# A hybrid attention and gMLP layer on 8 cores: inputs laid out per partition, another start, another order around the spatial gate

### Which function is being tuned?

```python
def reference(x, w_in, b_in, attn_sinks, gmlp_ln_g, gmlp_ln_b, gmlp_w_s, gmlp_b_s,
              w_branch_attn, w_branch_gmlp, w_out, ln1_g, ln1_b, w_up, w_down, ln2_g, ln2_b):
    for l in range(DEPTH):
        mixed = token_mixer(x, w_in[l], b_in[l], attn_sinks[l], gmlp_ln_g[l], gmlp_ln_b[l],
                            gmlp_w_s[l], gmlp_b_s[l], w_branch_attn[l], w_branch_gmlp[l], w_out[l])
        x = layer_norm(DEEPNORM_ALPHA * x + mixed, ln1_g[l], ln1_b[l])
        x = layer_norm(DEEPNORM_ALPHA * x + squared_relu_mlp(x, w_up[l], w_down[l]), ln2_g[l], ln2_b[l])
    return x

def token_mixer(x, w_in, b_in, sinks, g_ln_g, g_ln_b, g_w_s, g_b_s, w_br_a, w_br_g, w_out):
    h = jnp.einsum('bsd,de->bse', x, w_in) + b_in
    q, k, v, z, gate_a, gate_g = jnp.split(h, offs, axis=-1)
...
    y_a = sliding_window_attention(q, k, v, sinks) @ w_br_a                          # (B,S,D)
    y_g = chunked_spatial_gating(jax.nn.gelu(z), g_ln_g, g_ln_b, g_w_s, g_b_s) @ w_br_g  # (B,S,D)
    mix = jax.nn.sigmoid(gate_a) * y_a + jax.nn.sigmoid(gate_g) * y_g
    return mix @ w_out

def chunked_spatial_gating(z, ln_g, ln_b, w_s, b_s):
...
    u, v = jnp.split(z, 2, axis=-1)
    v = layer_norm(v, ln_g, ln_b)
    vc = v.reshape(B, nc, CHUNK, GMLP_GROUPS, GMLP_GROUP_DIM)
    w = jnp.where(causal[None], w_s, jnp.zeros((), w_s.dtype))        # (G, C, C)
    mixed = jnp.einsum('gts,bnsgd->bntgd', w, vc) + b_s.T[None, None, :, :, None]
    return u * mixed.reshape(B, S, GMLP_WIDTH)

def squared_relu_mlp(x, w_up, w_down):
    return jnp.square(jax.nn.relu(x @ w_up)) @ w_down
```

### What does the change do?

The host lays out every weight chunk and every half of x so that each partition's data is contiguous in memory, in the order of the stream, and each chunk becomes one transfer. At the start only the first quarter (two of eight k tiles) of x and of the first weights is loaded in float32 and cast on chip; the other three quarters of each come through GpSimd's casting transfers, which no longer wait for a cast. A small activation loads the gelu table at the start. The column of biases is loaded third; the row of zv's biases is loaded after the second quarter's products. The spatial gate's constants are prepared at the beginning of `rest` instead of its end. The spatial gate takes its PSUM banks from 6 and 7, and the other products from zu on use 0 to 5 until attention sets its own. All four copies of each k product go to ScalarE, where two were VectorE's. The scheduler looks 16 instead of 10 operations ahead on TensorE. The tile of x is now split into three contiguous parts; index changes that only follow from this are left out of the diff below.

```diff
@@ -92,7 +92,7 @@
 
     def schedule(self):
 
-        look = {"pe": 10, "act": 8, "dve": 12, "pool": 6, "sp": 3}
+        look = {"pe": 16, "act": 8, "dve": 12, "pool": 6, "sp": 3}
         seen_after = {"pe": 0.3, "act": 0.2, "dve": 0.15, "pool": 0.2, "sp": 0.2}
         left = {e: list(self.ops[e]) for e in ENGS}
         order = {e: [] for e in ENGS}
...
@@ -236,14 +236,11 @@
     def din(name, shape):
         return nc.dram_tensor(name, list(shape), F32, kind="ExternalInput").ap()
 
-    xT_d = din("xT", [D, TOK + 128])
+    NW = 33
+    xt_d = din("xt", [2 * NG, 128, 4096])
+    xh_d = din("xh", [NG, 128, 1024])
+    wst_d = din("wst", [NW, 128, 4096])
     x_d = din("x", [TOK, D])
-    w_in_d = din("w_in", [D, IN_W])
-    w_bra_d = din("w_bra", [D, D])
-    w_brg_d = din("w_brg", [D, D])
-    w_out_d = din("w_out", [D, D])
-    w_up_d = din("w_up", [D, DFF])
-    w_down_d = din("w_down", [DFF, D])
     bcol_d = din("bcol", [128, 52])
     brow_d = din("brow", [128, 256])
     bzv_d = din("bzv", [128, 1024])
...
@@ -347,6 +338,12 @@
         def set_banks(banks):
             pool["banks"] = banks
             pool["i"] = 0
+
+        spb = {"i": 0}
+
+        def sbank():
+            spb["i"] ^= 1
+            return 6 + spb["i"]
 
         def bank():
             b = pool["banks"][pool["i"] % len(pool["banks"])]
...
@@ -414,43 +411,27 @@
             return timed(P.op("pe", f, reads=R, writes=W), 8 * 0.216 * width(out) / 512)
 
 
-        def cols(view, c0):
-            return lambda e, s: [e.dma_start(out=s[:, :].rearrange("p (k n) -> p k n", k=8), in_=view[:, :, c0:c0 + 512])], 1
-
-        def pair(vA, cA, vB, cB):
-            def f(e, s):
-                dA = s[:, 0:2048].rearrange("p (k n) -> p k n", k=8)
-                dB = s[:, 2048:4096].rearrange("p (k n) -> p k n", k=8)
-                return [e.dma_start(out=dA, in_=vA[:, :, cA:cA + 256]), e.dma_start(out=dB, in_=vB[:, :, cB:cB + 256])]
-            return f, 2
-
-        def down(f0):
-            return lambda e, s: [e.dma_start(out=s[:, :].rearrange("p (f n) -> p f n", f=4), in_=w_down_v[:, f0:f0 + 4, :])], 1
-
         stream = []
         for g in range(NG):
-            stream += [((g, "zv", i), cols(w_in_v, 2560 + i * 512)) for i in range(2)]
-            stream += [((g, "zu", i), cols(w_in_v, 1536 + i * 512)) for i in range(2)]
-            stream += [((g, "kv", 0), cols(w_in_v, 1024))]
-            stream += [((g, "q", i), cols(w_in_v, i * 512)) for i in range(2)]
-            stream += [((g, "gb", i), pair(w_in_v, 4608 + i * 256, w_brg_v, i * 256)) for i in range(4)]
-            stream += [((g, "ga", i), pair(w_in_v, 3584 + i * 256, w_bra_v, i * 256)) for i in range(4)]
-            stream += [((g, "o", i), cols(w_out_v, i * 512)) for i in range(2)]
+            stream += [(g, "zv", 0), (g, "zv", 1), (g, "zu", 0), (g, "zu", 1), (g, "kv", 0), (g, "q", 0), (g, "q", 1)]
+            stream += [(g, "gb", i) for i in range(4)]
+            stream += [(g, "ga", i) for i in range(4)]
+            stream += [(g, "o", 0), (g, "o", 1)]
             for fh in range(2):
-                stream += [((g, "up", fh * 4 + i), cols(w_up_v, (fh * 4 + i) * 512)) for i in range(4)]
-                stream += [((g, "dn", fh * 4 + i), down((fh * 4 + i) * 4)) for i in range(4)]
+                stream += [(g, "up", fh * 4 + i) for i in range(4)]
+                stream += [(g, "dn", fh * 4 + i) for i in range(4)]
         rs = {"next": 0, "free": list(range(NSLOT)), "where": {}}
 
         def ring_pump():
             while rs["free"] and rs["next"] < len(stream):
-                cid, (loader, ndma) = stream[rs["next"]]
+                cid, i = stream[rs["next"]], rs["next"] % NW
                 rs["next"] += 1
                 s = rs["free"].pop(0)
                 rs["where"][cid] = s
                 new = Buf("ringn")
                 Prog.alias_after([new], B_ring[s])
                 B_ring[s] = [new]
-                timed(P.op("pool", (lambda loader, s: lambda e: loader(e, ring[s]))(loader, s), writes=[new], dma=True, ndma=ndma,
+                timed(P.op("pool", (lambda i, s: lambda e: e.dma_start(out=ring[s][:, :], in_=wst_d[i]))(i, s), writes=[new], dma=True,
                            chan=ring_chan[s]), 6.7)
 
         ring_chan = [Buf("ringc%d" % i) for i in range(NSLOT)]
...
@@ -476,9 +457,9 @@
         B_x = {"h": [Buf("xh")], 0: [Buf("x0_%d" % i) for i in range(4)], 1: [Buf("x1")]}
 
         def load_x(g, part):
-            lo, hi = {"h": (0, 128), 0: (128, 640), 1: (640, 1152)}[part]
-            timed(P.op("pool", lambda e: [e.dma_start(out=xT[:, :, lo:hi], in_=xT_v[:, :, g * G + lo:g * G + hi])],
-                       writes=B_x[part], dma=True, ndma=1, chan=B_x[part][0]), 6.7 * (hi - lo) / 512)
+            src = xh_d[g] if part == "h" else xt_d[2 * g + part]
+            timed(P.op("pool", lambda e: e.dma_start(out=xp[part].rearrange("p k t -> p (k t)"), in_=src),
+                       writes=B_x[part], dma=True, chan=B_x[part][0]), 1.7 if part == "h" else 6.7)
 
 
         B_bzv = Buf("bzv")
...
@@ -493,35 +474,27 @@
         B_ring[1] = [Buf("r1_%d" % i) for i in range(4)]
         B_x[1] = [Buf("x1_%d" % i) for i in range(4)]
 
-        stage = [(reg1[:, i * 1024:(i + 1) * 1024], Buf("stage%d" % i)) for i in range(8)]
+        warm = sb("warm", [128, 2])
+        P.op("dve", lambda e: e.memset(warm[:], 0.0), writes=[C["warm"]])
+        act(warm[:, 1:2], warm[:, 0:1], AF.Gelu_apprx_tanh, [C["warm"]], [C["warm"]])
+        stage = [(reg1[:, i * 1024:(i + 1) * 1024], Buf("stage%d" % i)) for i in range(2)]
+        ld(stage[0][0], xt_d[0][:, 0:1024], [stage[0][1]])
+        ld(stage[1][0], wst_d[0][:, 0:1024], [stage[1][1]])
+        ld(bcol[:], bcol_d[:, :], [C["bcol"]])
+        xflat = {th: xp[th].rearrange("p k t -> p (k t)") for th in range(2)}
+
+        def first(dst, src, kp, B):
+            timed(P.op("pool", lambda e: e.dma_start(out=dst[:, kp * 1024:(kp + 1) * 1024], in_=src[:, kp * 1024:(kp + 1) * 1024]),
+                       writes=[B[kp]], dma=True), 1.65)
+        cp(xflat[0][:, 0:1024], stage[0][0], [stage[0][1]], [B_x[0][0]])
+        act(ring[0][:, 0:1024], stage[1][0], AF.Copy, [stage[1][1]], [B_ring[0][0]])
+        for kp in range(1, 4):
+            first(xflat[0], xt_d[0], kp, B_x[0])
+            first(ring[0], wst_d[0], kp, B_ring[0])
         for kp in range(4):
-            k0, k1 = 2 * kp, 2 * kp + 2
-            for i, src in ((0, xT_v[:, k0:k1, 128:640]), (1, w_in_v[:, k0:k1, 2560:3072])):
-                sg_, bsg = stage[2 * kp + i]
-                ld(sg_.rearrange("p (k n) -> p k n", k=2), src, [bsg])
-        ld(bcol[:], bcol_d[:, :], [C["bcol"]])
-        ld(bzv, bzv_d[:, :], [B_bzv])
-        casts = []
+            first(ring[1], wst_d[1], kp, B_ring[1])
         for kp in range(4):
-            k0, k1 = 2 * kp, 2 * kp + 2
-            casts.append(cp(xT[:, k0:k1, 128:640], stage[2 * kp][0].rearrange("p (k n) -> p k n", k=2), [stage[2 * kp][1]], [B_x[0][kp]]))
-            act(ring[0][:, k0 * 512:k1 * 512], stage[2 * kp + 1][0], AF.Copy, [stage[2 * kp + 1][1]], [B_ring[0][kp]])
-
-        def first_x(th, kp):
-            lo, k0, k1 = 128 + th * 512, 2 * kp, 2 * kp + 2
-            timed(P.op("pool", lambda e: e.dma_start(out=xT[:, k0:k1, lo:lo + 512], in_=xT_v[:, k0:k1, lo:lo + 512]),
-                       writes=[B_x[th][kp]], dma=True), 1.65)
-
-        def first_w(s, kp):
-            k0, k1 = 2 * kp, 2 * kp + 2
-            o = P.op("pool", lambda e: e.dma_start(out=ring[s][:, k0 * 512:k1 * 512].rearrange("p (k n) -> p k n", k=2),
-                                                   in_=w_in_v[:, k0:k1, 2560 + s * 512:3072 + s * 512]),
-                     writes=[B_ring[s][kp]], dma=True)
-            timed(o, 1.65).deps.add(casts[1])
-        for kp in range(4):
-            first_w(1, kp)
-        for kp in range(4):
-            first_x(1, kp)
+            first(xflat[1], xt_d[1], kp, B_x[1])
         ring_pump()
         load_x(0, "h")
 
...
@@ -653,7 +625,9 @@
                 return o
 
             if g == 0:
-                zv_half(0, 0, range(2), False)
+                zv_half(0, 0, range(1), False)
+                o = zv_half(0, 0, range(1, 2), False)
+                ld(bzv, bzv_d[:, :], [B_bzv], [o])
                 zv_half(0, 0, range(2, 3), False)
                 zv_half(0, 0, range(3, 4), True)
                 zv_half(0, 1, range(4), True)
...
@@ -670,8 +644,8 @@
                 zv_half(1, 1, range(1, 3), False)
                 zv_half(1, 0, range(3, 4), True)
                 zv_half(1, 1, range(3, 4), True)
-                rest = [lambda: zv_B(4), lambda: [zv_B(5), zv_C(4)], lambda: [zv_B(6), zv_C(5)], lambda: [zv_B(7), zv_C(6)],
-                        lambda: [zv_C(7), prepare_consts()], spatial_bias]
+                rest = [prepare_consts, lambda: [zv_B(4), spatial_bias()], lambda: [zv_B(5), zv_C(4)], lambda: [zv_B(6), zv_C(5)],
```

(53 more changed lines are left out.)

### What did one profiled run look like?

How to read it: one execution, slowest core, us unless ns; L and a number is a source line. 1 busy time by engine, 2 the same in 40 slices (tenths; PEclk the granted TensorE clock), 3 DMA queues, 4 the chain that set the end, 5 groups by cost and what they waited for, 6 DMA issues and landing times.

```text
span 1063.8 us, 16948 instructions; the slowest of 8 cores (1058.9 to 1063.8 us)
## 1 busy us (share of the span) xinstructions
PE 1023.1 (96%) x6002; PEld 496.9 (47%) x6002; DVE 616.0 (58%) x1088; ACT 363.9 (34%) x480; POOL 128.7 (12%) x162
## 2 busy tenths in 40 slices
PE   4996999999999999999999999999999999999996
PEld 1443555554444444444444554555444444444442
DVE  1748467774768421334788755777576842123377
ACT  2251377772134300231013427777314341013200
POOL 3220001100121000100123100100002200010001
PEclk9997999999999999999999999999999999999998
DMA  9998336343499760875169933632448378069012
GB/s 221 202 161 101 40 41 81 41 64 77 99 146 166 147 86 1 114 126 97 65 131 179 123 40 41 80 41 41 100 83 134 67 136 118 1 82 156 1 60 100
DMA packets 90515, 100.75 MB, mean 95 GB/s; under 512 B 4672, under 2 KB 74944, under 8 KB 89920
## 3 DMA queue, kind: packets, MB, share of 16 engines
q0 software_dynamic: 81344, 71.83, 48.7%
q1 hardware_dynamic: 9088, 27.83, 7.7%
HBM read 163.09 MB, written 8.39 MB: 161 GB/s over the span
## 4 chain that ended last, share of the span: by engine, by line
PE 90%; DVE 4%; issue 2%; DMA 2%; ACT 1%; SPq 1%; DVEq 0%; POOLq 0%; ACTq 0%
PE ps L412 60%; PE ps L1099 20%; PE ps L876 2%; PE ps L894 2%; PE ps L841 2%; DMA bcol_s<-bcol 2%; DVE scr L384 1%; PE ps L640 1%; PE ps L750 1%; DVE regK L389 1%; PE ps L924 1%; PE ps L1015 1%; DVE lst L572 1%; SPq L402 1%; ACT scr L395 0%
## 5 line engine op out<-in xcount | busy, mean ns | idle before, releaser
L412 PE MATMUL ps<-reg,ring 128*128 128x512 bf16 x1536 | 344.6, 379 | 0.0
L412 PE MATMUL ps<-xT_s,ring 128*128 128x512 bf16 x1120 | 253.0, 376 | 3.1 <-DVE scr L384 1.6
L395 ACT ACTIVATE scr<-ps 128x512 f32<-128x512 f32 (+1 forms) x192 | 141.3, 736 | 272.6 <-PE ps L412 257.4
L412 PEld LDWEIGHTS ps<-reg,ring 128*128 128x128 bf16 x1536 | 147.7, 98 | 172.5 <-issue 1.7
L1099 PE MATMUL ps<-ring,reg 128*128 128x512 bf16 x1024 | 221.7, 379 | 0.0
L412 PEld LDWEIGHTS ps<-xT_s,ring 128*128 128x128 bf16 x1120 | 104.8, 98 | 119.9 <-issue 8.9
L1099 PEld LDWEIGHTS ps<-ring,reg 128*128 128x128 bf16 x1024 | 100.2, 98 | 120.8
L384 DVE SCALAR_TENSOR_TENSOR reg<-ps,scr 128x512 bf16<-128x512 f32 x128 | 87.5, 690 | 113.4 <-ACT scr L395 112.9
L849 DVE CUSTOM_DVE_ANT_1 scr<-ps,masks 128x1024 f32<-128x1024 f32 x64 | 78.2, 1222 | 56.3 <-PE ps L841 28.7
L576 POOL TENSOR_TENSOR lst<-lst,mhalf 128x1 f32<-128x1 f32 x48 | 45.0, 938 | 320.8 <-DVE lst L389 320.7
L395 ACT ACTIVATE scr<-scr,amx 128x1024 bf16<-128x1024 f32 x64 | 73.3, 1145 | 26.3 <-DVE amx L384 22.0
(11 more groups left out here) (69 smaller groups left out, 676.5 us busy)
## 6 DMA issues: line engine op xcount, KB each, us to landing
ring<-w_up POOLq DMA_DIRECT2D x16, 1024.0 KB, 12.3
ring<-w_down POOLq DMA_DIRECT2D x16, 1024.0 KB, 16.1
ring<-w_in POOLq DMA_DIRECT2D x12, 1024.0 KB, 29.2
ring<-w_in POOLq DMA_DIRECT2D x16, 512.0 KB, 8.4
regK<-x SPq DMA_DIRECT2D x16, 512.0 KB, 5.7
y<-scr SPq DMA_DIRECT2D x15, 512.0 KB, 2.6
lnbuf<-lnrep SPq DMA_DIRECT2D x4, 1024.0 KB, 10.4
ring<-w_brg POOLq DMA_DIRECT2D x8, 512.0 KB, 17.3
```

What stands on the lines that cost most here:

```text
L395: return timed(P.op("act", lambda e: e.activation(out=out, in_=in_, func=func, bias=bias, scale=scale), reads=R, writes=W), 0.28 + width(o ...
L412: r = e.matmul(out, lhsT=a, rhs=b, start=(k == 0), stop=(k == 7))
```

### What were the times without the change?

| what | value |
|---|---|
| time, median of 3 runs | 1067.32 us |
| time of the profiled execution | 1065.34 us |
| span of its slowest core | 1063.8 us |
| TensorE busy | 1023.1 us (96%) |
| VectorE busy | 616.0 us (58%) |
| ScalarE busy | 363.9 us (34%) |
| GpSimd busy | 128.7 us (12%) |
| mean granted TensorE clock, by core | 0.987 to 0.993 |
| packets of all transfers | 90515, of 100.75 MB |

### Faster or slower?

Run time stayed within half a per cent, up by 0.37%.

| | before | after |
|---|---|---|
| time, median of 8 runs each | 1067.43 us | 1071.39 us |
| time of the profiled execution | 1065.34 us | 1070.79 us |
| span of its slowest core | 1063.8 us | 1069.2 us |
| packets of the casting queue, MB | 81344, 71.83 | 11808, 73.41 |
| its packets' time, share of 16 engines | 48.7% | 41.9% |

The changed kernel is slower: ratio 1.0037, 95% interval 1.0026 to 1.0048, which is 4 us. Executions in which a die ran at a lower clock are left out of every ratio here and of the times of the experiments.

What follows compares the result with a forecast made beforehand. TensorE was taken to bound the kernel nearly everywhere, with gains only in the first 30 us and around each group's spatial gate. Sum 8 + 12 + 2 = 22 us gave 1045 us, range 1036 to 1057.

Steps and rivals of the forecast that it cites:

- 8 us at the start: First 30 us: two staged loads and the bias load third win about 8 us of 19.4 us lost.
- 12 for preparing the gate's constants earlier: Spatial gate, first group, 75 to 130 us: earlier constants bring it near the second group, 12 us won.
- 2 for VectorE's copies and the separate banks: Spatial gate: k copies off VectorE, busy 19.0 of 25 us, and separate banks win about 2 us over both groups.
- win nothing, since no ring load is waited for: Later stages, after the start: contiguous transfers win nothing, because TensorE waits for no ring load.
- 2.5 for an earlier first product: Start: TensorE waits 11.5 us for staged weights; first matmul expected near 9 us, 2.5 us won.
- 3.6 for the wait for the gate column: Start: the 3.6 us wait for the small gate column, its bias load queued behind eight large ones, goes.
- 1.5 for the stream of the other pieces: Start: the stream of other pieces starts at once but moves the same bytes; another 1.5 us given.
- The 17.3 us of loss: Spatial gate, first group, 75 to 130 us: TensorE idle 8.2 + 2.3 us, lower clock costs 5.0 + 1.8 us.
- the idle 3.0 us and the clock loss of 1.5 us: Spatial gate, second group, constants ready: idle 3.0 us, 1.5 us lost at clock 0.97; first group expected near that.
- My sentence for the slower side: Cast-on-chip transfers feed the start slower, late bias row holds evictions, gate waits on VectorE: 1075 us; chance of slower 0.03.

### Why was the prediction wrong?

The prediction was 1045 us, faster by 22 us; measured were 1071.4 us, slower by 4. Its sum had three terms (8 us at the start, 12 for preparing the gate's constants earlier, 2 for VectorE's copies and the separate banks), and its fatal step was a sentence about none of them: that the contiguous transfers "win nothing, since no ring load is waited for". I priced the layout only on the queue that it changes, and did not ask what larger pieces do to the other queue.

**Main cause: large casting pieces hold back SyncE's small loads.** Contiguous chunks raised the mean packet of the casting queue (the transfers that GpSimd issues) between 36 us and the landing of the constants from 1.0 to 6.4 KB. SyncE's three dependent loads (gate weights, triangle, identity) then took 13.5, 23.2 and 18.4 us instead of 7 to 8 each, the last landed at 91.4 us instead of 58.7, and TensorE stood 18.2 us before the first product with the prepared constants. With the old memory rows and everything else of the change kept, these loads took 7.3 to 9.0 us, the wait was gone and the kernel took 1054.4 us: the layout costs 16 to 17 us within this change. Put alone into the kernel before, for the weights only, it made that kernel 0.70% slower. With the contiguous order kept but padded so that no piece is larger than 2 KB read, the loads took 7.2 to 8.9 us and the kernel 1057.4 us, so the size of the pieces holds them back and not where they lie. Moving triangle, identity and sinks up in SyncE's queue, without their waits for one another and with nothing else changed, gave 1056.3 us, 14 to 15 of these 16 to 17 us: late constants are nearly the whole damage.

How a packet's size reaches the other queue: from 36 to 90 us the two queues moved nearly the same number of packets (1104 and 1283) but 7.11 and 2.62 MB, and from 60 to 75 us, when both had work, 430 and 430. That is what engines give that take packets of the two queues in turn, though the views do not show the order of single packets. The counts of the kernel before are nearly equal too while SyncE's loads were moving, 1312 and 1172 from 40 to 56 us. A packet of SyncE's queue then waits for one of the casting queue, however large. By their share of 16 engines for 54 us (77.2% and 16.4%) a casting packet took 0.60 us and one of SyncE's 0.11 us, where a casting packet of the kernel before took 0.12 us (74.9% of 24 us, 2485 packets). An estimate from this: nine loads of SyncE's queue, of 8 KB to 1 MB, made 1296 packets in the kernel before; if each load has equally many, that is 144, or 9 on each engine, and 9 pairs of 0.71 us make 6.4 us. With the queue reordered, the two loads of 64 KB measured 6.5 us each. The Trainium skill, page "DMA: Bandwidth & Descriptors", section "Queues, rings and completion order", says that each engine goes round the queues that have work and switches only at packet boundaries; the equal packet counts, 430 and 430, agree with that.

**The start, predicted at 8 us, brought none.** The 8 us were 2.5 for an earlier first product, 3.6 for the wait for the gate column and 1.5 for the stream of the other pieces. The first product came at 9.7 us instead of 11.5 and the wait of 3.6 us was gone, as said, but six waits for pieces of the stream, 6.9 us together, took their place: the step that failed is the 1.5 us that I gave the stream as a gain. By 30 us TensorE had loaded 48 weight tiles on the slowest core, where the kernel before had 49 (54 and 61 in the mean of the eight cores). With the old rows it was 71 (71 in the mean), 22 or 10 more, which is 4.6 or 2.1 us at the pace of the kernel before from 30 to 45 us, 71 in 15 us; yet that kernel's ratio was 0.9884 and that of one with the old start and only the gate's stage changed 0.9898, 1.5 us apart with overlapping intervals. Most of the lead was lost when TensorE waited for the halo of x (the 128 tokens ahead of the group) on the same stream, 5.9 and 5.2 us: behind it the two kernels went on at 71.6 and 73.8 us.

**The gate's stage, predicted at 12 + 2 = 14 us, was right in kind.** Alone in the kernel before, where the constants still landed at 59.6 us, it gave 1055.2 us, a ratio of 0.9898, or 10.7 us. The split was off: the first group gained 5.0 us (first store at 497.3 instead of 502.2 us) and the second about 5 us, where I had given 12 us to the first and the second a part of 2 us. The 17.3 us of loss from which the 12 were taken were also too large: they counted the lowered clock over idle time that was counted already, and over the busy time alone (16.8 us at 0.80, 27.7 us at 0.94) they are 15.6 us. In the first group of this kernel, with the gate's stage changed alone, TensorE now ran ahead of the loads and stood 5.2 us for the halo of x, a wait that the slower gate had hidden, and the clock was 0.90 and 0.92 in the two windows around it. In the second group the idle 3.0 us and the clock loss of 1.5 us in the window from 600 to 650 us vanished altogether (busy 50.0 of 50 us, clock 1.00), where I had taken that level as the floor.

**Where the 14 us went.** In the full change the gate's stage could win only in the second group (6.0 us). In the first, the early preparation met constants that were not there. Putting the preparation back to its old place left a wait of 17.6 us and 1068.5 us (ratio 1.0020 instead of 1.0037), so the early place was at most a small part of the harm. My sentence for the slower side named late feeding of the start and a gate that waits on VectorE, at 1075 us; VectorE is indeed the engine named in TensorE's wait, but it had itself been waiting for the identity's load.

### What carries over to other kernels?

Before making the transfers of one queue larger, list the small loads of the other queues that run beside it and what depends on them: here packets six times as large made 64 KB loads take 18 to 23 us instead of 7 to 8, and 16 to 17 of 1071 us hung on them. Issue such constants early, without false dependences between them, and ahead of big loads in their queue; a faster stage then still has to be checked against the next load that it will meet. Larger pieces are worth having where a transfer is waited for: here they cut the casting queue's share of engine time from 50.6% to 41.9% and TensorE gained nothing from it.

### What did the runs show of the hardware that was not expected?

Two queues that share the engines moved equally many packets while both had work, 430 and 430 from 60 to 75 us of the changed kernel, at mean sizes of 5.4 and 0.6 KB. So a small load beside a queue of large packets paid for its pieces more than for its bytes: with SyncE's queue reordered 512 KB landed in 13.3 us, and two loads of 64 KB behind it took 6.5 us each, an eighth of the bytes in half the time.

At the start the order in memory mattered: by 30 us, in the mean of the eight cores, the kernel with the old rows had loaded 71 weight tiles (69 to 74), the one with padded pieces of the same 2 KB in partition order 56 (50 to 60), and the contiguous one 54 (46 to 64). The size of the pieces made no difference there beyond the spread of the cores. Why reading partition by partition feeds the start more slowly stays open; it was not tried further.
